# A two-block transformer forward pass on one core: reordering the start, the seams between stages, and the router

**Trace summary.** One profiled execution on the slowest core, in us unless ns is written; L12 is line 12 of the kernel. 1 busy time (PEld: TensorE's weight loads), 2 busy tenths in 40 slices (PEclk: granted clock), 3 DMA queues, 4 the chain that ended last, 5 costly groups with the idle time before them and its releaser, 6 DMA issues.

```text
span 2381.8 us, 33760 instructions
## 1 busy us (share of the span) xinstructions
PE 2269.9 (95%) x14374; PEld 1309.8 (55%) x14374; DVE 732.8 (31%) x1700; ACT 453.4 (19%) x905; POOL 49.2 (2%) x70
## 2 busy tenths in 40 slices
PE   7999999999999999999999989999999999999977
PEld 5755766856674457777677644543343344443322
DVE  2582666234654324342146452210010000000000
ACT  1322425523413320000132241200000010000000
POOL 3400000000000000000000000000000000000000
PEclk9999999999999999999999999999999999999999
DMA  8954754333232157575322323899999999999998
GB/s 283 217 202 150 257 205 170 132 115 106 73 110 106 71 200 281 216 282 186 142 65 82 143 71 114 312 409 404 405 409 409 401 409 409 399 395 362 409 407 334
DMA packets 213301, 586.57 MB, mean 246 GB/s; under 512 B 17472, under 2 KB 19600, under 8 KB 213152
## 3 DMA queue, kind: packets, MB, share of 16 engines
q1 hardware_dynamic: 209264, 577.07, 65.0%
q0 software_dynamic: 3488, 6.01, 1.4%
q10 hardware_dynamic: 400, 1.34, 0.2%
HBM read 583.33 MB, written 1.06 MB: 245 GB/s over the span
## 4 chain that ended last, share of the span: by engine, by line
PE 84%; DVE 5%; ACT 3%; DMA 3%; SPq 2%; issue 1%; DVEq 1%; ACTq 0%
PE PSB L2877 15%; PE PSA L387 10%; PE PSA L402 9%; PE PSB L2757 8%; PE PSA L2921 7%; PE PSB L2889 4%; PE PSA L2720 4%; PE PSA L808 3%; PE PSA L2095 2%; PE PSA L1958 2%; PE PSA L2940 2%; DMA RING<-in_w_moe 2%; PE PSA L420 2%; SPq L3250 1%; PE PSB L2069 1%
## 5 line engine op out<-in xcount | busy, mean ns | idle before, releaser
L2877 PE MATMUL PSB<-RING,Y 128*64 128x512 f32 x1792 | 406.0, 596 | 21.8 <-DMA RING<-in_w_moe 11.9
L387 PE MATMUL PSA<-RING,HT 128*128 128x512 f32 (+1 forms) x704 | 301.6, 582 | 0.0
L2877 PEld LDWEIGHTS PSB<-RING,Y 128*64 128x64 f32 x1792 | 127.3, 137 | 248.5 <-issue 224.6
L402 PE MATMUL PSA<-HT,RING 128*128 128x256 f32 x1024 | 230.9, 384 | 10.8 <-DMA RING<-in_w_in_ab 6.5
L2921 PE MATMUL PSA<-RING,ROW 128*64 128x512 f32 x896 | 203.6, 608 | 16.9 <-issue 16.5
L402 PEld LDWEIGHTS PSA<-HT,RING 128*128 128x128 f32 x1024 | 194.6, 192 | 41.0 <-issue 15.2
L387 PEld LDWEIGHTS PSA<-RING,HT 128*128 128x128 f32 x704 | 131.5, 191 | 140.9 <-issue 135.9
L3085 DVE TENSOR_TENSOR PROJ<-PROJ,PSB 128x512 f32<-128x512 f32 x28 | 18.2, 685 | 547.9 <-PE PSB L2877 547.9
L2757 PE MATMUL PSB<-HT,RING 128*128 128x256 f32 x832 | 183.8, 379 | 0.0
L2757 PEld LDWEIGHTS PSB<-HT,RING 128*128 128x128 f32 x832 | 158.1, 190 | 32.6 <-issue 12.4
L2921 PEld LDWEIGHTS PSA<-RING,ROW 128*64 128x64 f32 x896 | 65.3, 140 | 142.3 <-issue 140.7
(11 more groups left out here) (476 smaller groups left out, 2296.6 us busy)
## 6 DMA issues: line engine op xcount, KB each, us to landing
RING<-in_w_moe SPq DMA_DIRECT2D x332, 1024.0 KB, 15.3
RING<-in_w_ada SPq DMA_DIRECT2D x24, 2048.0 KB, 11.2
RING<-in_w_dense SPq DMA_DIRECT2D x21, 2048.0 KB, 12.0
RING<-in_w_in SPq DMA_DIRECT2D x20, 2048.0 KB, 7.8
RING<-in_w_in_c SPq DMA_DIRECT2D x15, 2048.0 KB, 8.0
RING<-in_w_in_ab SPq DMA_DIRECT2D x10, 2048.0 KB, 16.5
RING<-in_w_out SPq DMA_DIRECT2D x4, 2048.0 KB, 7.6
RING<-in_w_out_ab SPq DMA_DIRECT2D x3, 2048.0 KB, 8.0
```

Source lines behind the costliest of these rows:

```text
L387: mm = pe.matmul(PSA[:, lane[k], 512 * t:512 * t + cols], HT[:, c, P * t:P * t + P], W[:, c, 0:cols], start=(c == 0), stop=(c == KC - 1))
L402: mm = pe.matmul(PSA[:, lane[k], S * j:S * j + S], W[:, c, P * j:P * j + P], HT[:, c, :], start=(c == 0), stop=(c == KC - 1))
L2877: mm = pe.matmul(WIDE_BANKS[i][WIDE * which:WIDE * which + WIDE, :], HTG[:, c, WIDE * which:WIDE * which + WIDE], W[which][:, c - per * kh ...
```

**Old kernel.**

| what | value |
|---|---|
| median of 3 runs | 2384.31 us (2382.44 to 2386.05) |
| the profiled execution | 2383.62 us, its span 2381.8 us |
| TensorE (PE) busy | 2269.9 us, 95% of the span |
| VectorE (DVE), ScalarE (ACT) busy | 732.8 us, 453.4 us |
| GB/s in the 40 slices of the span, slices 26 to 40 | 312 409 404 405 409 409 401 409 409 399 395 362 409 407 334 |
| expert weights | 332 loads of 1,024 KB, median 15.3 us from issue to landing |

**Reference program.**

```python
def first_block(x, ...):
    for layer in range(2):
        # layer 0: dilated attention beside a gated scan; layer 1: a gated scan
        y = _mixer_ab(x, ...) if layer == 0 else _mixer_c(x, ...)
        x = _layer_norm(ALPHA * x + y, ln_gain[layer], ln_bias[layer])
    return x

def second_block(x, c, ...):
    for l in range(2):
        sh_m, sc_m, g_m, sh_f, sc_f, g_f = split(silu(c) @ w_ada[l] + b_ada[l])
        h = rms_norm(x, norm_mix[l]) * (1 + sc_m) + sh_m
        # gated delta rule (y_a) and sparse attention (y_b), from h @ w_in[l]
        x = x + g_m * ((gate_a * y_a + gate_b * y_b) @ w_out[l])
        h = rms_norm(x, norm_ffn[l]) * (1 + sc_f) + sh_f
        f = swiglu(h, w1, w3, w2) if l == 0 else moe_ffn(h, w_router, ...)
        x = x + g_f * f
    return x

def moe_ffn(h, w_router, w1, w3, w2):          # 8 experts, FFN_DIM 3584
    top_val, top_idx = top_k(h @ w_router, 2)
    combine = ...                              # softmax of the two values, placed by expert
    for e in range(8):
        out = out + combine[..., e:e + 1] * swiglu(h, w1[e], w3[e], w2[e])
    return out
```

**Patch.**

- **Start.** `x` is loaded by row tile, and the first weight item in two halves; the identity comes first and by itself, and the tables and small constants are loaded after it. Their first users stand one product later.
- **Seams.** The turned copies, sums and statistics between stages work on halves of a row tile; some of the last products of tile 1 are put after tile 0's (`LATE`, `pe_out_part`, the order in `out`).
- **Attention in the second block.** ScalarE takes the turned head pair ahead of the next pair's exponentials.
- **Ring.** A feed-forward stage begins with two mixer slots, then 4 and 5, which wait for the turned mixer output to be taken, where all three scratch slots had waited for the whole scratch.
- **Router.** For row tile 0 its turns, logits, choice and places run amid the last products of the mixer; its part of the gathers runs while tile 1 is chosen. The gate row is turned in the first expert turn.

The diff, cut to its core:

```diff
+        def slot_order():
+
+            a, b, c, d = [(items[-1][1] + 1 + j) % MIX_SLOTS for j in range(MIX_SLOTS)]
+            return [a, b, 4, 5, c, 6, d]
...
-            pe.wait_ge(sem("x_and_tables"), 32)
-            pe_turn(pe, X, KC, "x")
-            pe.wait_ge(sem("turned_taken"), KC // 2)
-            project_features(pe, AB_Q)
...
+            for t in range(NT):
+                pe.wait_ge(sem(f"x_loaded{t}"), 32 - 16 * t)
+                for hf in range(2):
+                    for c in range(4):
+                        mm = pe.transpose(PSB[:, 2 * t + hf, P * c:P * c + P], X[:, t, 512 * hf + P * c:512 * hf + P * c + P], ident)
+                    mm.then_inc(sem("turned"), 1)
+            turns["pe"] = 4
+            pe.wait_ge(sem("turned_taken"), 4)
+            pe.wait_ge(sem("first_columns"), 16)
+            project_features(pe, AB_Q, lambda j: wait_item(pe, AB_Q) if j == 1 else None, loaded=True)
+
+            def tables(j):
...
+            project_features(pe, AB_K, tables)
...
+            pe_turn_from(pe, Y3, 4)
...
+            pe_out_item(pe, C_OUT[0], YT4[0], first=True, between=scan_begun)
+            wait_item(pe, C_OUT[1])
+            for hf in range(2):
+                pe_out_part(pe, C_OUT[1], YT4[1], 0, hf, range(4))
+                scan(2, 4 + hf)
+            pe_out_part(pe, C_OUT[1], YT4[1], 1, 0, range(4))
...
+            need(pe, "ymt_taken")
+            for hf in range(2):
+                out(0, 0, hf)
+            for b in range(2):
+                pe.wait_ge(sem(f"half_taken{b}"), HALVES * (l + 1))
+            mix_turn(1)
+            out(0, 1, 0)
+            wait_item(pe, L["out"][1])
+            need(pe, "ymt_taken")
+            for hf in range(2):
+                out(1, 0, hf).then_inc(sem("mixed"), 1)
+            out(0, 1, 1, range(0, 2))
+            if l:
+                pe_router_turn(pe, 0, 0)
+                pe_router_turn(pe, 0, 1)
+            out(0, 1, 1, range(2, 4)).then_inc(sem("item_used"), 1)
+            if l:
+                need(pe, "gate_spread")
+                pe.matmul(PSA[:, 0, N_EXP:2 * N_EXP], CF[:, C_ONE:C_ONE + P], router_shift, start=True, stop=True)
+                for hf in range(2):
+                    pe_router_logits(pe, 0, hf)
+            mm = out(1, 1, 0)
+            if l:
+                mm.then_inc(sem("mixed"), 1)
+                need(pe, "chosen")
+                pe.matmul(PLACES[:, 0:8], CF[:, C_BEFORE:C_BEFORE + P], chosen[:, 0, :], start=True, stop=True)
+                pe.matmul(PLACES[:, 8:16], CF[:, C_ONE:C_ONE + P], chosen[:, 0, :], start=True, stop=False,
+                          skip_group_check=True).then_inc(sem("places"), 1)
+            out(1, 1, 1).then_inc(sem("item_used"), 1)
...
             act_rs(act, o_ss)
             for t in range(NT):
                 take_half(act, l, L["mg"][1], GATES[1], t)
+            act_pair_probs(act, l, 0)
             take_pair_turn(act, OAT, 0)
-            act_pair_probs(act, l, 0)
             act_pair_probs(act, l, 1)
             for k in range(HEAD_PAIRS):
                 if k == 3:
                     for t in range(NT):
                         take_half(act, l, L["mg"][2], GATES[2], t)
                 act_pair_turned(act, l, k)
-                if k == 3:
-                    act_pair_probs(act, l, 4)
-                if k + 2 < HEAD_PAIRS and k != 2:
-                    act_pair_probs(act, l, k + 2)
+                if 1 <= k < HEAD_PAIRS - 1:
+                    act_pair_probs(act, l, k + 1)
...
+            def gather(piece, t):
+                mm = gather_piece(pe, piece, P + SOME.width, GATHER_BANKS[piece], SEL_FIRST, (t,))
+                if t:
+                    mm.then_inc(sem("misc"), 1)
+
+            pe_router_turn(pe, 1, 0)
+            need(pe, "select")
+            gather(0, 0)
+            pe_router_turn(pe, 1, 1)
+            for hf in range(2):
+                pe_router_logits(pe, 1, hf)
+            gather(1, 0)
+            gather(2, 0)
             need(pe, "chosen")
-            pe.matmul(PLACES[:, 0:8], CF[:, C_BEFORE:C_BEFORE + P], chosen[:, 0, :], start=True, stop=True)
-            pe.matmul(PLACES[:, 8:16], CF[:, C_BEFORE:C_BEFORE + P], chosen[:, 1, :], start=True, stop=False)
-            pe.matmul(PLACES[:, 8:16], CF[:, C_ONE:C_ONE + P], chosen[:, 0, :], start=False, stop=True).then_inc(sem("places"), 1)
+            pe.matmul(PLACES[:, 8:16], CF[:, C_BEFORE:C_BEFORE + P], chosen[:, 1, :], start=False, stop=True,
+                      skip_group_check=True).then_inc(sem("places"), 1)
             for t in range(NT):
                 mm = pe.matmul(COUNTS, CF[:, C_ONE:C_ONE + P], chosen[:, t, :], start=(t == 0), stop=(t == NT - 1))
             mm.then_inc(sem("places"), 1)
...
+        def dve_router_select(dve, t):
+            need(dve, "places")
+            dve.scalar_tensor_tensor(e_place[:, t, :], PLACES[:, 8 * t:8 * t + 8], 1.0, chosen[:, t, :], ALU.add, ALU.mult)
+            dve.drain()
+            dve_select(dve, 0, SEL_FIRST, (t,))
+            dve.drain().then_inc(sem("select"), 1)
 
...
+        LATE = 4
+
+        def hid(k):
+            late = k - (CHUNKS - LATE)
+            return HID[k % 2] if late < 0 else PROJ[:, 3 * D + S * late:3 * D + S * late + S]
 
...
-                    down(k - 1)
+                    down(k - 1, range(NT) if k - 1 < CHUNKS - LATE else (0,))
             ada_fold(pe, 1, PSB[:, 0, S:S + 48])
-            down(CHUNKS - 1)
+            down(CHUNKS - 1, (0,))
+            for k in range(CHUNKS - LATE, CHUNKS):
+                down(k, (1,))
...
 
             def gather(n):
                 misc(SCATTERS + 1 + n)
+
+            def gate_row(hf):
+                if hf:
+                    pe.wait_ge(sem("gate_row_taken"), 1)
+                else:
+                    pe.wait_ge(sem("misc_free"), FIRST_GATHERS)
+                for c in range(4):
+                    mm = pe.transpose(PSB[:, MISC, P * c:P * c + P], SPREAD[:, 4 * hf + c, :], ident)
+                mm.then_inc(sem("gate_row"), 1)
 
...
-            sp.dma_start(X[:, :, :], I["x"][0].rearrange("(t p) f -> p t f", p=P)).then_inc(sem("x_and_tables"), 16)
-            free = 0
+            for t in range(NT):
+                sp.dma_start(X[:, t, :], I["x"][0, P * t:P * t + P, :]).then_inc(sem(f"x_loaded{t}"), 16)
+            sp.dma_start(view(AB_Q)[:, :, 0:S], items[AB_Q][0][:, :, 0:S]).then_inc(sem("first_columns"), 16)
+            def wait_scratch(slot, layer):
+                if slot == 6:
+                    sp.wait_ge(sem("scratch_free"), layer + 1)
+                elif slot in (4, 5):
+                    sp.wait_ge(sem("ymt_taken"), 2 * layer + 2)
...
-                if n == FFN_FIRST:
-                    free = 1
-                if slot >= MIX_SLOTS:
-
-                    sp.wait_ge(sem("scratch_free"), free)
-                sp.dma_start(view(n), src).then_inc(sem(f"slot_loaded{slot}"), 16)
+                else:
+                    wait_scratch(slot, 0)
+                to = view(n)
+                if n == AB_Q:
+                    to, src = to[:, :, S:2 * S], src[:, :, S:2 * S]
+                sp.dma_start(to, src).then_inc(sem(f"slot_loaded{slot}"), 16)
 
...
-                    if slot < MIX_SLOTS:
-                        sp.wait_ge(sem("item_used"), released(last_in[slot]))
-                    else:
-                        sp.wait_ge(sem("scratch_free"), DEPTH)
+                    sp.wait_ge(sem("item_used"), released(last_in[slot]))
+                    wait_scratch(slot, 1)
```

More of the change, by code:

```diff
@@ L252, in network, with next_slot @@
                 FFN_FIRST, FFN_ADA, dense = len(items), {}, []
+                ORDER = slot_order()
+                def next_slot():
+                    return ORDER[(len(items) - FFN_FIRST) % SLOTS]
                 for g in range(GROUPS):
+                    gate, up = columns(w1, 512 * g, 512, next_slot()), columns(w3, 512 * g, 512, next_slot())
                     if g < GROUPS - 1:
@@ L256, in network @@
                             FFN_ADA[4 * g + q] = 2 * g + q - 1
[L257 to L260, removed]
+                            ada_item(1, 2 * g + q - 1, next_slot())
+                    dense.append((gate, up, rows(w2, 512 * g, next_slot())))
                 L["ffn"] = dense
@@ L811, in pe_out_item @@
                         mm.then_inc(sem("item_used"), 1)
-                    elif last and hf == 1:
+                    elif last and t == 0:
                         mm.then_inc(sem("out_half"), 1)
@@ L815, in pe_out_item, with pe_out_part, dve_norm_tile @@
                         between(2 * t + hf)
+        def pe_out_part(pe, it, YT4, t, hf, chunks_, last=False):
+            W = view(it)
+            for c in chunks_:
+                mm = pe.matmul(PSA[:, t, 512 * hf:512 * hf + 512], YT4[:, c, P * t:P * t + P], W[:, c, 512 * hf:512 * hf + 512],
+                               start=False, stop=(last and c == 3))
+            return mm
```

(121 more changed lines are left out.)

293 lines of the change are left out of this document (148 added, 145 removed).

**Estimate beforehand.** TensorE was taken to bound the kernel up to the experts, then TensorE and DMA together. Terms 8 + 3.5 + 3 + 3 + 5 gave 22.5 us, from 2384.31 to about 2361 us, range 2348 to 2374.

**Outcome.** Run time went down by 2.7%.

| | before | after |
|---|---|---|
| median of 4 runs | 2385.18 us | 2319.68 us (2317.82 to 2322.18) |
| ratio | | 0.9727, 95% interval 0.971 to 0.9744 |
| span of the profiled execution | 2381.8 us | 2316.0 us |

What follows compares the result with a forecast made beforehand.

Steps and rivals of the forecast that it cites:

- TensorE sets the time up to the experts: Before the experts, TensorE was said to be busy nearly throughout; from about 1500 us TensorE and DMA are both full.
- The attention's term: Second-block attention, both layers: ScalarE's new order was to take 3 to 4 us of 9.9 us of waits for exponentials.
- premise that only idle time can be recovered from TensorE: Up to the experts, TensorE's busy time was taken as fixed, so that only its idle time could be recovered.
- Start: Kernel start: with about half the data enough to begin, 8 us of 16.9 us of waits were to go.
- Seams: Between mixers and feed-forward: late tile 1 products hide 3 us behind the dense feed-forward, another 3 us at the other seams.
- Router: Router stretch before the experts: most of tile 0's chain hides under products, for 5 us.
- The experts moved as a whole: Expert stage: products and loads only move forward together; slots 4 and 5 free earlier, so the gain isn't lost to DMA.

**Why the prediction was wrong.**

**The main cause.** TensorE sets the time up to the experts, as was said, and the change removes waits and slow stretches all along it: 65 us, of which the largest piece is the second block's attention, 10.4 and 10.7 us in its two layers, 21 us together. There ScalarE copied each turned pair of heads only after a later pair's exponentials, and TensorE waited in front of an early turn of the delta rule's output. With only ScalarE's order put back the kernel took 2342.17 us, 21 to 22 us more than the changed one (each set against the kernel before that was timed beside it), and both attention stretches were longer even than before (82.72 and 83.14 us; 81.50 and 81.76 us before, 71.07 and 71.06 us after).

**The attention's term was mis-sized: 3 to 4 us forecast, 21 us measured.** This step failed most. It took only TensorE's waits for ScalarE that the trace names (9.9 us) and counted a third of them; it called them waits for exponentials, where the row names the line that copies the turned pair, which stood behind exponentials. It left out the 2.81 us wait for VectorE ahead of the delta rule's output, which stood in the trace once in each layer, and it priced idle time alone. In one attention stretch idle time fell from 8.80 to 1.72 us (81.50 less 72.70, and 71.07 less 69.35), and the busy time for the same 329 matmuls fell by another 3.35 us, while the granted clock rose from 0.96 to 1.00. Behind waits of 2 to 4 us the next products ran slower: with ScalarE's old order, four of them behind a wait of 4.12 us took 3.54 us at a granted clock of 0.51, where they take 1.88 us elsewhere; the clock's levels are 2.4 and 1.2 GHz. With the output's turn alone put back the kernel took 2326.52 us and each stretch was 4.3 us longer. The two parts don't add up: with the later turn in place, ScalarE has to take the first pair's exponentials ahead of it, or TensorE waits these 4.12 us for them.

**A part of the change was not priced at all.** Alternating the two directions in the gated scan's small score products takes a head's twelve products from 1.32 to 0.71 us, 9.8 us over 16 heads. There is no idle time around these products in either trace, so no list of waits shows it; it is busy time that the order of instructions sets. With the old order put back alone the group took 1.32 us again, the span was 10.0 us longer, and the kernel took 2327.53 us. The prediction's premise that only idle time can be recovered from TensorE was wrong here, and with the clock too: TensorE's busy time fell by 23.9 us in all.

**These three places together** (the order of the scan's products, ScalarE's order, and the later turn) are 29 us where 3.5 us were forecast: put alone into the kernel before, they took it from 2383.98 to 2355.19 us. All else brought some 36 us where 19 were forecast.

**Start: right in kind, low in size.** 8 us of the 16.9 us of waits for x and the first weights were forecast and 11.0 us came: the first weight product starts at 9.37 us, where it started at 20.40 us. The wait for x fell from 10.4 to 5.0 us and the one for the weights is gone. This was read from the traces, not tried by itself.

**Seams: twice the forecast.** Late products of row tile 1 were to hide the seams' idle time. Into the dense feed-forward 5.6 us came and behind it 6.3 us, where 3 us each were forecast. Again it is idle time and clock: 4.17 of 23.59 us were idle behind the dense feed-forward and the clock was 0.86, and now 0.22 of 17.29 us are idle at 1.00. Some 5 us of the first block's 14.9 us are left over beside the score products; none of this was tried by itself.

**Router: right in kind.** With tile 0's part under the mixer's products, 5 us were forecast; from the mixer's output to the experts the stretch is 6.4 us shorter (76.8 to 70.4 us), read from the traces alone.

**The experts moved as a whole, as forecast.** 447.38 us of their products take 446.89 us after, with the DMA engines at a share of 1.03 in both, and the whole gain arrives at the end. The prediction put this down to slots 4 and 5, which come free earlier. With the loads alone put back to the old order of the ring the kernel took 2323.85 us against 2319.68 us, and its trace lost 7.8 us within the experts; the intervals of the two overlap. With the three places alone on the kernel before, whose ring is the old one, the experts took 861.2 us (860.6 before), and the whole 29 us arrived at the end. So the earlier loads are needed for somewhere between none and 8 us of the gain, which stays open.

**What to carry to other kernels.**

Price a wait on the engine that sets the time by the whole stretch around it, between two products that both orders share: the idle time, and the busy time that the same products would take at the full clock. Then look at the busy time of groups of tiny products too, with count and mean, since their order can change it without a wait in sight. And where an engine serves two others in one queue, as ScalarE does here with copies for TensorE and exponentials, put ahead what the engine that sets the time waits for. When one engine's instruction moves, move the instruction that serves it in the other engine's queue with it.

**What the runs showed of the hardware.**

- Twelve small products of the gated scan with 32 or 64 result rows (24 instructions) take 1.32 us direction by direction and 0.71 us with the directions alternating, with no idle time in either. In the Trainium skill, TensorE: Matmul & The Clock Gate, section "Why this matters for your kernels", small products run concurrently when each writes another group of result partitions. The trace agrees in part. The products with 64 result rows stood two in a row on one place and now alternate between 0 and 64: 14.3 us of busy time over all heads became 7.2 us. Those with 32 result rows already alternated between two places, 0 and 64 or 32 and 96, in the old order, without any gain: 10.2 us, against 10.4 us with two in a row on one place and 5.3 us in the fast order.
- Waits of TensorE of 2.28 to 4.12 us cost more than themselves here: behind the 4.12 us wait four products took 3.54 us at a granted clock of 0.51, in place of 1.88 us, and in one attention stretch such slow products came to 3.35 us on top of 7.08 us of idle time.
- Over 447 us of the experts the DMA engines moved 406 GB/s at a share of 1.03 while TensorE was 98% busy (439.50 of 446.89 us). With slots 4 and 5 loaded later, a stretch of 100 us lost 3 us of products in one execution; the kernel before, with the same order of loads, lost none there (96.09 us busy, 96.51 after), so it is not shown that the loads were the cause.
